# In every LayerNorm VectorE multiplies the odd tiles by the inverse root, GpSimd only the even ones

## The edit

In each norm the tiles 1, 3, 5 and 7 are multiplied by `var` on VectorE, in the turn in which VectorE subtracts `mr` from them, right before that; a semaphore stands between the two. GpSimd multiplies tiles 0, 2, 4 and 6, and its turns for the odd tiles are empty. No turn moves on any engine.

```diff
+LY_ON_DVE = (1, 3, 5, 7)
...
+    V_LX = ev("dve_lnx", *LY_ON_DVE)
...
-    G_LY = ev("pool_lny", *range(KC))
+    G_LY = ev("pool_lny", *(k for k in range(KC) if k not in LY_ON_DVE))
...
         def norm_sub(L, k):
             w.wait_ge(*V_LN.at(L))
-            w.wait_ge(*G_LY.at(L, k))
+            if k in LY_ON_DVE:
+                tt(y[:, k, :], y[:, k, :], var, ALU.mult).then_inc(V_LX.s(L, k))
+                w.wait_ge(*V_LX.at(L, k))
+            else:
+                w.wait_ge(*G_LY.at(L, k))
             tt(y[:, k, :], y[:, k, :], mr, ALU.subtract).then_inc(V_LF.s(L, k))
...
         def norm_scale(L, k):
+            if k in LY_ON_DVE:
+                return
             w.wait_ge(*V_LN.at(L))
             gt(y[:, k, :], y[:, k, :], var, ALU.mult).then_inc(G_LY.s(L, k))
```

## The computation

```python
def layer_norm(x, g, b):
    mu = jnp.mean(x, -1, keepdims=True)
    var = jnp.mean(jnp.square(x - mu), -1, keepdims=True)
    return (x - mu) * lax.rsqrt(var + LN_EPS) * g + b

for i in range(2):                       # DEPTH
    u = y * (1 + sc_m) + sh_m
    h = gdn_mixer(u, ...) if i == 0 else pool_mixer(u, ...)
    y = layer_norm(DN_ALPHA * y + ga_m * h, ln_g[i, 0], ln_b[i, 0])
    u = y * (1 + sc_f) + sh_f
    y = layer_norm(DN_ALPHA * y + ga_f * swiglu(u, w_up[i], w_down[i]), ln_g[i, 1], ln_b[i, 1])
```

## Baseline

| | before |
|---|---|
| median of 3 runs | 2890.7 us (2889.52 to 2897.49) |
| the profiled execution, its own time | 2890.79 us |
| span of the profiled core | 2889.3 us |
| PE busy | 2328.3 us (81%) |
| DVE busy | 1614.7 us (56%) |
| ACT busy | 1631.6 us (56%) |
| POOL busy | 1196.2 us (41%) |
| chain that ended last, share | PE 56%, DVE 11%, ACT 10%, issue 9%, DMA 8%, POOL 4% |

### Its profile

The page is one execution under the profiler, slowest core; times in us unless marked ns, Lnnn a source line. Parts: engine busy times, 40 slices in busy tenths (PEclk is TensorE's granted clock), DMA queues, the critical chain, the costliest instruction groups (busy, mean ns, idle before and its releaser), DMA issues.

```text
span 2889.3 us, 53937 instructions; the slowest of 8 cores (2870.9 to 2889.3 us)
## 1 busy us (share of the span) xinstructions
PE 2328.3 (81%) x16890; PEld 1359.7 (47%) x16890; DVE 1614.7 (56%) x2654; ACT 1631.6 (56%) x2798; POOL 1196.2 (41%) x1530
## 2 busy tenths in 40 slices
PE   0677679978985899878966999779957995895997
PEld 0355468844543454534533555444524553443545
DVE  1567756365468647563477536564478533426534
ACT  0577676567476867574466665665568843312311
POOL 1355433353355436532346324543446443314312
PEclk9989777789997999989987999989978997896796
DMA  9677676455761587636542575656734666687696
GB/s 168 107 129 121 105 157 154 107 108 96 125 104 34 91 148 132 132 59 112 93 76 38 90 125 99 135 93 106 121 63 74 114 116 153 139 155 161 151 177 169
DMA packets 124641, 334.90 MB, mean 116 GB/s; under 512 B 14896, under 2 KB 16688, under 8 KB 124208
## 3 DMA queue, kind: packets, MB, share of 16 engines
q0 software_dynamic: 69840, 232.88, 49.7%
q1 hardware_dynamic: 54528, 98.59, 12.8%
HBM read 537.08 MB, written 28.62 MB: 196 GB/s over the span
## 4 chain that ended last, share of the span: by engine, by line
PE 56%; DVE 11%; ACT 10%; issue 9%; DMA 8%; POOL 4%; DVEq 0%; SPq 0%; ACTq 0%; POOLq 0%
PE ps L922 18%; PE ps L943 10%; PE ps L766 8%; POOL y L1747 3%; DMA XR<-x_p 3%; PE ps L1014 2%; DMA ws<-w_inp 2%; DVE big L1342 2%; PE ps L835 2%; PE ps L824 2%; PE ps L891 2%; DVE F L1348 2%; DVE H L1342 2%; DMA ws<-ada_wp 2%; PE ps L1041 2%
## 5 line engine op out<-in xcount | busy, mean ns | idle before, releaser
L922 PE MATMUL ps<-uf,ws 128*128 128x512 bf16 x2816 | 654.1, 384 | 30.6 <-ACT T L1239 11.4
L922 PEld LDWEIGHTS ps<-uf,ws 128*128 128x128 bf16 x2816 | 269.2, 99 | 342.4 <-issue 57.9
L766 PE MATMUL ps<-u,ws 128*128 128x512 bf16 x1536 | 393.4, 407 | 34.0 <-ACT F L1100 22.2
L1342 DVE TENSOR_TENSOR H<-H,ps 128x512 bf16<-128x512 bf16 x384 | 262.5, 684 | 248.4 <-PE ps L835 224.8
L1348 DVE SCALAR_TENSOR_TENSOR F<-F,convw 128x512 f32<-128x512 f32 x384 | 348.1, 906 | 32.6 <-DVE F L1348 0.5
L1169 ACT ACTIVATE H<-ps 128x512 bf16<-128x512 f32 x384 | 226.8, 591 | 165.3 <-PE ps L824 138.1
L943 PE MATMUL ps<-big,ws 128*128 128x512 bf16 x1408 | 312.2, 379 | 4.7 <-DVE big L1342 1.5
L1342 DVE TENSOR_TENSOR big<-T,ps 128x512 bf16<-128x512 f32 x176 | 120.6, 686 | 290.7 <-PE ps L922 258.5
L766 PEld LDWEIGHTS ps<-u,ws 128*128 128x128 bf16 x1536 | 151.9, 103 | 221.4 <-issue 89.6
L1239 ACT ACTIVATE T<-ps 128x512 f32<-128x512 f32 x176 | 105.0, 598 | 256.9 <-PE ps L922 256.3
L1747 POOL TENSOR_TENSOR Pt<-Pt,cst 128x512 f32<-128x512 f32 x128 | 170.0, 1328 | 176.4 <-DVE H L1342 114.6
(11 more groups left out here) (259 smaller groups left out, 4536.5 us busy)
## 6 DMA issues: line engine op xcount, KB each, us to landing
ws<-w_upp POOLq DMA_DIRECT2D x176, 512.0 KB, 7.1
ws<-w_inp POOLq DMA_DIRECT2D x96, 512.0 KB, 8.3
ws<-w_dnp POOLq DMA_DIRECT2D x128, 352.0 KB, 6.3
ws<-ada_wp POOLq DMA_DIRECT2D x48, 512.0 KB, 9.7
XR<-x_p SPq DMA_DIRECT2D x64, 256.0 KB, 5.8
Pt<-crow_d SPq DMA_DIRECT2D x64, 256.0 KB, 5.5
big<-S_in SPq DMA_DIRECT2D x64, 256.0 KB, 4.2
ws<-w_outp POOLq DMA_DIRECT2D x32, 512.0 KB, 7.2
```

The costliest lines, as they stand in the source:

```text
L766: ins = pe.matmul(pt, wt[:, k, hh_(step % 2)], u_t[:, k, :], start=(k == 0), stop=(k == KC - 1))
L922: ins = pe.matmul(pt, wt[:, k, hh_(0 if kind == "ug" else 1)], uf[:, k, :], start=(k == 0), stop=(k == KC - 1))
L1342: return v.tensor_tensor(out=out, in0=in0, in1=in1, op=op)
```

## Timing with the edit

The edit cost 0.81% of the run time.

The change makes the kernel slower: 2917.4 us (median of 4 runs, 2909.9 to 2921.3) against 2892.7 us for the kernel before (2889.5 to 2897.5; the three runs of the table above and one more). The ratio is 1.0081, 95% interval 1.0054 to 1.0108, some 23 us.

A forecast was written before the change was run, and what follows sets the result against it. It took a GpSimd-VectorE chain in the norms, paced by VectorE's load, as the bound: 4.4 us more, less 1.3 and 0.9 given back, leaves 2.2 a norm, 35 us; about half absorbed, 16 us remains: 2907 us, range 2888 to 2926.

The forecast's parts named there:

- What bounds the norm: Around each of 16 LayerNorms: a GpSimd-VectorE chain, not TensorE; VectorE's load sets the pace, its waits for GpSimd only 14.0 us.
- The stretch of an odd multiplication: VectorE's odd multiplications in each norm: 0.70 us alone, 1.49 beside GpSimd; two of four stretched by 0.79 us.
- The spacing of a dependent pair: VectorE's odd tiles in each norm: the four multiplications were counted at 0.70 us each, before the stretches.
- What is given back: VectorE in each norm: at most 1.3 us of idle time and 0.9 us of stretched convolution operations come back.
- How much reaches the end: From norms to whole time: of 35 us, about half absorbed by TensorE's queued projection or feed-forward work, 16 us remaining.
- The other side: In the norms: halving GpSimd's part frees VectorE, all 14.0 us of waits go, 2877 us; faster by over 0.3%, chance 0.22.

## Review

### Why the kernel became slower, and why the prediction was right in sum and wrong in three of its terms

**The main cause.** VectorE sets the pace of nearly all the norms, not GpSimd. Its fixed turns there also hold the convolution's and the delta rule's operations, and before the change it was busy 11.84 of 12.90 us in the first norm and 212.7 of 240.0 us in all 16. GpSimd was busy 206.2 us in them, nearly as much, so the busy shares alone don't tell the two apart; but although a GpSimd multiplication takes 1.27 us and there are eight, VectorE waited for them only 14.0 us in the whole run. So what VectorE is given lengthens the norms by more than what is taken off GpSimd shortens them. Shown by runs: with the odd multiplications left out on both engines the kernel was 0.63% faster than before (some 18 us); with them on VectorE, the one difference, it was 0.81% slower, so that their load there costs 1.45%, some 42 us (in the norms 23.1 us were won and 48.9 us lost again). With all eight left on GpSimd and the odd ones done on VectorE besides, it was 1.92% slower. The change is the sum of a relief of 18 us and a load of 42 us.

**What bounds the norm: right, but for the last one.** The prediction took from 14.0 us of waits that GpSimd was not the pacer. After the change these waits are 0.5 us, and the 16 norms, from mean times root to the last subtraction, have grown from 240.0 to 265.8 us. In the last norm GpSimd did set the pace: VectorE waited 0.54 us for it four times, and with the odd multiplications left out the norm fell from 10.8 to 8.1 us. In a chain of waits an engine can look long only because it works while the real pacer is busy with something else; whether it is waited for tells more.

**The stretch of an odd multiplication: right in kind, too large.** The prediction took from an operation with two SBUF operands, 0.70 us alone and 1.49 us beside GpSimd, that two of four would be stretched by 0.79 us in each norm, 25 us in all. Measured were 858 ns on average against 685 median: 64 x 0.173 = 11 us. The prediction counted 32 stretched ones at 0.79 us; 20 took over 750 ns, and the excess was 0.56 us each on average. GpSimd is done with four tiles too early to meet the later odd ones, and what a meeting costs depends on how far GpSimd has got. On the eight cores 152 of 512 multiplications began while a GpSimd operation had more than 0.15 us to go, and 144 of these ended 0.54 to 0.56 us after it. With the second operand in PSUM no such operation was over 689 ns, and the norms were 11.5 us shorter than in the change. The Trainium skill, in "GPSIMD Engine Reference", section Specifications, lists GpSimd's SBUF interfaces as shared with VectorE, with contention for VectorE instructions that have two SBUF inputs. The trace of the changed kernel agrees: VectorE's operations on `y` took 668 to 689 ns with one operand in PSUM, and up to 1790 ns with both in SBUF.

**The spacing of a dependent pair: missing.** The prediction counted 0.70 us for a multiplication. Operations that don't depend on each other start 0.60 us apart, but the subtraction waits for its own multiplication and starts 0.79 us after it, so each adds 0.79 us: 64 x 0.79 = 50.6 us rather than 44.8. With the multiplication placed one turn ahead, the norms were 8.4 us shorter, though the first multiplication of a norm then met more of GpSimd's work (1.75 us).

**What is given back: about right.** It counted at most 1.3 us a norm of idle time and 0.9 us of the convolution's operations, 35 us in 16 norms. VectorE's idle time in the norms fell from 27.3 to 15.6 us, of which 64 x 0.10 = 6.4 us are the new gaps inside the dependent pairs, so 18.1 us came back, 13.5 of them waits for GpSimd. VectorE's other operations in the norms took 13.3 us less (mean of eight cores), 10.2 of it in the convolution's scalar-tensor-tensor operations. Over all norms that makes 50.6 + 11 - 18.1 - 13.3 = 30 us against 25.8 measured; the last 4 us stay open. In the first norm the sum closes: 4 x 0.79 + 0.46 of stretch - 0.82 of convolution - some 0.7 of waits = 2.1 us, and the stretch grew from 12.8 to 14.9 us. Where VectorE had idled more, the norm grew less: in the last one it was busy 8.44 of 10.80 us before and 10.66 of 11.10 after, and the norm grew by 0.3 us. The six norms with about 2 us or more of idle time before grew by 0.8 us on average, the other ten by 2.1.

```profile
2873.40:2884.20 10.80, 2.04 (x8) 1.77 (x8) 8.44 (x20) 5.62 (x7) 9.85 (x8) 0.50 0.51 193
...
2892.00:2903.10 11.10, 2.04 (x8) 1.78 (x8) 10.66 (x25) 5.48 (x7) 5.48 (x4) 0.50 0.46 172
```

**How much reaches the end: wrong, and made up for by the first.** The prediction had 2.2 us a norm, 35 us, and let TensorE's queued work absorb half, for 16 us. Measured were 25.8 us in 16 norms, 1.6 us each, and some 23 us in the time: nearly nothing was absorbed. The gaps between the norms, where catching up would show, sum to 2004.6 us before and 2005.5 after, though single cores differ by up to 20 us, so that a few us can't be told. The other runs say the same: with the odd multiplications left out the norms lost 23.1 us and the time some 18; with them done on VectorE besides GpSimd's eight the norms gained 57.3 us and the time some 55. TensorE's waits for VectorE's products of the delta rule (`H`) grew by 14.6 us (us in total, times, longest; before, then after):

```profile
PE ps L835 <- DVE H L1342: 74.1, 41, 18.8
...
PE ps L837 <- DVE H L1344: 88.7, 50, 18.7
```

So the time of 2917.4 us lies within 2888 to 2926 us, 10 us over the forecast of 2907, since an overestimated cost per norm met an absorption that didn't happen. That is luck in part: with the measured 25.8 us and the half absorbed the same sum gives some 2904 us, and with its own 35 us and nothing absorbed 2926, the edge of the range.

**The other side.** The faster outcome of 2877 us supposed that GpSimd's relief alone would decide. The relief is real, and the run with nothing put on VectorE took 2869.7 us; it is VectorE's load that outweighs it.

### What to carry to other kernels

Before work is moved between engines, read how long the receiver really waited for the engine that is to be relieved, and how busy the receiver is in that stretch: an average of 56% for VectorE hid 92% in the first norm. Count a small dependent pair by the distance of its starts (0.79 us here), not by its duration (0.69), and let an operation with two SBUF operands that starts beside one of GpSimd's end 0.55 us after that one. When two engines run fixed interleaved turns, don't count on a delay on the pacer being made up for later merely because TensorE is busy 81% of the whole: here it was not.

### What the runs showed of the hardware that was not expected

VectorE starts an independent operation of 128x512 in float32 0.60 us after the last one, though each lasts 0.68 us; a semaphore wait on the one just before, whose result it reads, makes it 0.79 us. A VectorE multiplication with both operands in SBUF that began while a GpSimd tensor-tensor operation had more than 0.15 us to go ended 0.54 to 0.56 us after GpSimd's (144 of 152 cases in the changed kernel, 210 of 210 with the multiplication one turn ahead), so that the first one of a norm took 1.15 or 1.75 us by where it began. And the stretching goes with how much GpSimd does beside it: the same 64 multiplications took 858 ns on average beside four multiplications a norm on GpSimd, 1163 ns beside eight, while GpSimd's own went from 1387 ns (VectorE's operand in PSUM) to 1482 ns (in SBUF).
